# Seven block products for half of two MLP second projections

### What is the reference?

```python
for l in range(L):
    ...
    z = rms_norm_2(h, norm2_g[l])
    h = h + jnp.square(jax.nn.relu(z @ w_mlp1[l])) @ w_mlp2[l]
return rms_norm_2(h, final_norm_g)
```

### What does the change do?

The first half of each MLP (16 hidden tiles) is now two passes of 8 tiles each, `stage_mlp_fast`. In a pass the first part computes 8 hidden tiles as before, and besides them sums and differences of their token halves and of tile halves on GpSimd, split into high and low parts by ScalarE and VectorE. The second part takes the 1024x1024 piece of `w_mlp2` in four pairs of units; each pair is a 2x2 block matrix of blocks of 512 x 128, and `x` gets its product from seven block products (the Winograd form of Strassen's scheme) with 256 tokens each, 4 x 3 matmuls per product, 28 products per pass. Four sums of weight blocks per pair (128x512 each) are made on GpSimd; ScalarE and VectorE split each of the 28 left factors (128x512); VectorE and GpSimd combine the seven results in PSUM into `x`. The order of the weight units in HBM traffic, the counters of units and the waits at the boundaries follow. The second half of each MLP is as before.

The diff, cut to its core:

```diff
-            for name in ("in2", "out2", "mlp1a", "mlp2a", "mlp1b", "mlp2b"):
-                add(f"{name}_{layer}")
+            add(f"in2_{layer}")
+            add(f"out2_{layer}")
+            for q in range(2):
+                units.extend(t_w[f"mlp1a_{layer}"][KD * q:KD * (q + 1)])
+                units.extend(t_w[f"mlp2a_{layer}"][q::2])
+            add(f"mlp1b_{layer}")
+            add(f"mlp2b_{layer}")
...
+        def ring_free(n):
+
+            if fast_place(n) is None:
+                return lo_ok.sem, normal_number(n)
+            f, i = fast_place(n)
+            return signals["fast_lo"].count(28 * f + 7 * (i // 2) + 6 + i % 2)
+
+        def slot_free(n):
+
+            if fast_place(n) is None:
+                return unit_used.sem, normal_number(n)
+            f, i = fast_place(n)
+            return signals["fast_done"].count(28 * f + (26 if i == KD - 2 else 28))
 
...
+        def fast_tiles(s):
+
+            return (sb(s, "fast_g", 4, 3, LAT // 2), sb(s, "fast_h", 2, 5, LAT // 2),
+                    (sbr(s, "fast_g_hi", 4, 2, LAT // 2), sbr(s, "fast_g_lo", 4, 2, LAT // 2)),
+                    (sbr(s, "fast_h_hi", 4, 5, LAT // 2), sbr(s, "fast_h_lo", 4, 5, LAT // 2)),
+                    sb(s, "fast_relu", 2, LAT), sb(s, "fast_s", 4, 4 * P), sb(s, "fast_x1", 2, LAT // 2),
+                    sb(s, "fast_u2", 2, LAT // 2), sb(s, "fast_u3", 2, LAT // 2))
+
+        def stage_mlp_fast(z, x, rstd, tiles, sums_of_squares=None):
+
+            g_f, h_f, g, h, r, s_w, x1, u2, u3 = tiles
...
+            A11, A12, A21, A22 = range(4)
+            S1, S2, S4, S3 = range(4)
+            OF_RAW = {0: A11, 2: A12, 6: A22}
+            OF_SUM = {1: S1, 3: S4, 4: S2, 5: S3}
+            INDEX = {s: i for i, s in OF_SUM.items()}
+            BANK = (0, 2, 5, 6, 1, 3, 4)
+
...
+            def source(i):
+
+                p, j = divmod(i, 7)
+                return raw(p, OF_RAW[j]) if j in OF_RAW else s_w[:, OF_SUM[j], :]
+
+            def fast_high(act, i):
+
+                p, j = divmod(i, 7)
+                if j in OF_RAW:
+                    landed(act, p, OF_RAW[j])
+                else:
+                    after(act, fast_pre, 16 * f + 4 * p + OF_SUM[j] + 1)
+                if i < 4:
+                    act.wait_ge(*slot_free(first - 2 + i // 2))
+                else:
+                    after(act, fast_done, 28 * f + i - 3)
+                nc.scalar.copy(half_slot(w_hi, i), source(i)).then_inc(*fast_hi.one())
+
+            def fast_low(dve, i):
+
+                after(dve, fast_hi, 28 * f + i + 1)
+                nc.vector.tensor_tensor(half_slot(w_lo, i), source(i), as_f32(half_slot(w_hi, i)),
+                                        ALU.subtract).then_inc(*fast_lo.one())
+
+            def weight_sum(pool, p, which):
+
+                landed(pool, p, A11)
+                landed(pool, p, A21)
+                after(pool, fast_pre, 16 * f + 4 * p + which)
+                after(pool, fast_lo, 28 * f + 7 * (p - 1) + INDEX[which] + 1)
+                a, b, op = {S1: (raw(p, A21), raw(p, A22), ALU.add), S2: (s_w[:, S1, :], raw(p, A11), ALU.subtract),
+                            S4: (raw(p, A12), s_w[:, S2, :], ALU.subtract),
+                            S3: (raw(p, A11), raw(p, A21), ALU.subtract)}[which]
+                nc.gpsimd.tensor_tensor(s_w[:, which, :], a, b, op).then_inc(*fast_pre.one())
+
+            with stage_block() as block:
+                @block.sync
+                def _(sp):
+                    stream_weights(sp, KD, beyond=-1)
+
+                @block.gpsimd
+                def _(pool):
+                    for n in range(KD):
+                        k = n % 4
+                        pool.wait_ge(*squared.at(n + 1))
+                        if n < 4:
+                            nc.gpsimd.tensor_tensor(g_f[:, k, 1, :], g_f[:, k, 2, :], g_f[:, k, 0, :],
+                                                    ALU.subtract).then_inc(*made_t.one())
+                            continue
+                        b = h_f[:, k % 2]
+                        nc.gpsimd.tensor_tensor(b[:, 2, :], b[:, 1, :], g_f[:, k, 1, :],
+                                                ALU.subtract).then_inc(*made_t.one())
+                        nc.gpsimd.tensor_tensor(b[:, 3, :], b[:, 1, :], g_f[:, k, 2, :],
+                                                ALU.subtract).then_inc(*made_t.one())
+                        pool.wait_ge(*made_t.at(4 + 3 * k + 1))
+                        nc.gpsimd.tensor_tensor(b[:, 4, :], b[:, 0, :], b[:, 2, :],
+                                                ALU.subtract).then_inc(*made_t.one())
+                        for which in ((S1,), (S2,), (S4, S3), ())[k]:
+                            weight_sum(pool, 0, which)
+
+                @block.tensor
+                def _(pe):
+                    for n in range(KD):
+                        w = unit(pe)
+                        pe.wait_ge(*evac.at(n - 3))
+                        if n < 4:
+                            after(pe, *((fast_x1, 4 * f) if n == 0 else (fast_post, 28 * f)))
+                        mm = product_of_norm(pe, w, z, ps[:, 0, :], 1 - KD, sums_of_squares) if fresh and n == 0 \
+                            else product(pe, w, z, ps[:, n % 4, :], LAT)
+                        mm.then_inc(*unit_used.one())
+
+                @block.scalar
+                def _(act):
+                    split_hi(act, 1)
+                    if fresh:
+                        root_of_sum(act, 4, rstd[:], root_ok, 1)
+                    for n in range(KD):
+                        k = n % 4
+                        act.wait_ge(*unit_used.at(n + 1))
+                        split_hi(act, n + 2)
+                        for i in (0, 1) if n == 6 else (2,) if n == 7 else ():
+                            fast_high(act, i)
+                        if n < 4:
+                            act.wait_ge(*made_t.at(n + 1))
+                            nc.scalar.copy(g[0][:, k], g_f[:, k, 0:2, :]).then_inc(*high.one())
+                        else:
+                            act.wait_ge(*squared.at(n + 1))
+                            nc.scalar.copy(h[0][:, k, 0:2, :], h_f[:, k % 2, 0:2, :]).then_inc(*high.one())
+                            if n == 7:
+                                fast_high(act, 3)
+                            act.wait_ge(*made_t.at(4 + 3 * (k + 1)))
+                            nc.scalar.copy(h[0][:, k, 2:5, :], h_f[:, k % 2, 2:5, :]).then_inc(*high.one())
+
+                @block.vector
+                def _(dve):
+                    def low_of_sums(k):
+                        dve.wait_ge(*high.at(4 + 2 * (k + 1)))
+                        nc.vector.tensor_tensor(h[1][:, k, 2:5, :], h_f[:, k % 2, 2:5, :], as_f32(h[0][:, k, 2:5, :]),
+                                                ALU.subtract).then_inc(*low.one())
+
+                    split_lo(dve, 1)
+                    if fresh:
+                        dve.wait_ge(*root_ok.at(1))
+                        nc.vector.reciprocal(rstd[:], rstd[:]).then_inc(*rs_ok.one())
+                        dve.wait_ge(*rs_ok.at(1))
+                    for n in range(KD):
+                        k = n % 4
+                        split_lo(dve, n + 2)
+                        for i in (0, 1) if n == 6 else ():
+                            fast_low(dve, i)
+                        dve.wait_ge(*unit_used.at(n + 1))
+                        nc.vector.scalar_tensor_tensor(out=r[:, n % 2, :], in0=ps[:, n % 4, :], scalar=0.0,
+                                                       in1=rstd[:], op0=ALU.max,
+                                                       op1=ALU.mult).then_inc(*evac.one())
+                        dve.wait_ge(*evac.at(n + 1))
+                        halves = r[:, n % 2, :].rearrange("p (v c) -> p v c", v=2)
+                        dst = g_f[:, k, 0:3:2, :] if n < 4 else h_f[:, k % 2, 0:2, :]
+                        nc.vector.tensor_tensor(dst, halves, halves, ALU.mult).then_inc(*squared.one())
+                        if n == 7:
+                            fast_low(dve, 2)
+                        if n > 4:
+                            low_of_sums(k - 1)
+                        if n < 4:
+                            dve.wait_ge(*high.at(n + 1))
+                            nc.vector.tensor_tensor(g[1][:, k], g_f[:, k, 0:2, :], as_f32(g[0][:, k]),
+                                                    ALU.subtract).then_inc(*low.one())
+                        else:
+                            dve.wait_ge(*high.at(4 + 2 * k + 1))
+                            nc.vector.tensor_tensor(h[1][:, k, 0:2, :], h_f[:, k % 2, 0:2, :], as_f32(h[0][:, k, 0:2, :]),
+                                                    ALU.subtract).then_inc(*low.one())
+                    fast_low(dve, 3)
+                    low_of_sums(3)
+            stage_end()
+            at["hi"] = at["lo"] = first + KD
+
```

(158 more changed lines are left out.)

16 lines of the change are left out of this document (14 added, 2 removed).

### What did one profiled run look like?

One profiled execution on the slowest core, in us unless ns is written; L12 is line 12 of the kernel. 1 busy time (PEld: TensorE's weight loads), 2 busy tenths in 40 slices (PEclk: granted clock), 3 DMA queues, 4 the chain that ended last, 5 costly groups with the idle time before them and its releaser, 6 DMA issues.

```text
span 2558.7 us, 45647 instructions
## 1 busy us (share of the span) xinstructions
PE 2501.0 (98%) x19556; PEld 2056.1 (80%) x19556; DVE 1408.1 (55%) x1949; ACT 1014.6 (40%) x1672; POOL 257.1 (10%) x218
## 2 busy tenths in 40 slices
PE   7999999999999999999999999999999999999999
PEld 5766787788988888788888877788888876888887
DVE  4454897546676555566653556553453455552542
ACT  4355775433334223333333437331233357321232
POOL 0300002224320000111111010100001010100001
PEclk9999999969999999999999999999999999999999
DMA  7211210000006665233323221233333211233232
GB/s 283 95 56 58 77 56 26 4 3 4 4 11 237 197 215 164 83 93 96 99 91 99 91 75 50 91 99 99 94 95 99 90 61 62 93 99 97 94 99 74
DMA packets 82761, 231.27 MB, mean 90 GB/s; under 512 B 7808, under 2 KB 26624, under 8 KB 82432
## 3 DMA queue, kind: packets, MB, share of 16 engines
q1 hardware_dynamic: 81696, 226.52, 27.3%
q10 hardware_dynamic: 864, 1.84, 0.2%
HBM read 217.84 MB, written 10.49 MB: 89 GB/s over the span
## 4 chain that ended last, share of the span: by engine, by line
PE 91%; DVE 5%; ACT 2%; issue 1%; DMA 1%; POOL 0%; SPq 0%; POOLq 0%; DVEq 0%; ACTq 0%
PE ps L332 61%; PE ps L2758 6%; PE ps L1677 5%; PE ps L342 3%; PE ps L824 2%; PE ps L1683 1%; PE ps L1702 1%; PE ps L1718 1%; PE ps L813 1%; PE ps L2812 1%; PE ps L2843 1%; PE ps L1952 1%; DVE row_max L854 1%; PE ps L1770 1%; PE ps L1758 1%
## 5 line engine op out<-in xcount | busy, mean ns | idle before, releaser
L313 DVE TENSOR_TENSOR w_lo<-ring,w_hi 128x1024 fp32r<-128x1024 f32 x338 | 416.4, 1232 | 773.6 <-ACT w_hi L300 773.3
L300 ACT CAST w_hi<-ring 128x1024 fp32r<-128x1024 f32 x338 | 353.6, 1046 | 896.3 <-PE ps L332 792.9
L332 PE MATMUL ps<-u_hi,w_hi 128*128 128x512 f32 x864 | 338.0, 391 | 2.5 <-DVE u_lo L2568 2.5
L332 PE MATMUL ps<-u_lo,w_hi 128*128 128x512 f32 x864 | 336.8, 390 | 0.0
L332 PE MATMUL ps<-u_hi,w_lo 128*128 128x512 f32 x864 | 336.7, 390 | 0.0
L332 PE MATMUL ps<-mid_hi,w_hi 128*128 128x512 f32 x672 | 261.4, 389 | 0.0
L332 PE MATMUL ps<-mid_lo,w_hi 128*128 128x512 f32 x672 | 261.4, 389 | 0.0
L332 PE MATMUL ps<-mid_hi,w_lo 128*128 128x512 f32 x672 | 261.4, 389 | 0.0
L332 PEld LDWEIGHTS ps<-u_hi,w_hi 128*128 128x128 f32 x864 | 162.5, 188 | 38.0 <-issue 3.2
L332 PEld LDWEIGHTS ps<-u_hi,w_lo 128*128 128x128 f32 x864 | 162.6, 188 | 33.9
L332 PEld LDWEIGHTS ps<-u_lo,w_hi 128*128 128x128 f32 x864 | 162.6, 188 | 33.9 <-issue 0.5
(11 more groups left out here) (500 smaller groups left out, 4684.0 us busy)
## 6 DMA issues: line engine op xcount, KB each, us to landing
ring<-in_w_up SPq DMA_DIRECT2D x44, 512.0 KB, 3.5
ring<-in_w_in SPq DMA_DIRECT2D x42, 512.0 KB, 3.5
ring<-in_w_merge SPq DMA_DIRECT2D x32, 512.0 KB, 3.7
o_tok<-in_w_mod_rest SPq DMA_DIRECT2D x32, 512.0 KB, 5.2
ring<-in_w_mlp1a SPq DMA_DIRECT2D x32, 512.0 KB, 3.5
ring<-in_w_mlp2a SPq DMA_DIRECT2D x32, 512.0 KB, 3.5
ring<-in_w_mlp1b SPq DMA_DIRECT2D x32, 512.0 KB, 3.5
ring<-in_w_mlp2b SPq DMA_DIRECT2D x32, 512.0 KB, 3.5
```

The source lines that it names most:

```text
L300: nc.scalar.copy(w_hi[:, slot, 0:width], ring[:, n % RING, 0:width]).then_inc(*hi_ok.one())
L313: nc.vector.tensor_tensor(w_lo[:, slot, 0:width], ring[:, n % RING, 0:width], as_f32(w_hi[:, slot, 0:width]), ALU.subtract).then_inc(*lo_o ...
L332: mm = nc.tensor.matmul(dst[:, a:b], w[wi][:, k * P:(k + 1) * P], src[xi][:, k0 + k, a:b], start=start and k == wi == xi == 0, stop=stop a ...
```

### How long did it take before?

| what | value |
| --- | --- |
| time, median of 3 runs | 2544.77 us (2544.43 to 2545.21) |
| profiled execution: its time, and its span in the trace | 2560.53 us, 2558.7 us |
| mean granted clock, share of full speed | 0.985 |
| busy share: PE, PEld, DVE, ACT, POOL | 98%, 80%, 55%, 40%, 10% |
| chain that ended last, by engine | PE 91%, DVE 5%, ACT 2%, issue 1%, DMA 1% |
| chain, line 332 (`product`) | 61% |
| 2300 to 2350 us: PE busy, matmuls, granted clock | 50.00 us, 223, 1.00 |
| 2536 to 2550 us: PE busy, matmuls, granted clock | 13.94 us, 117, 1.00 |

### What happened to the run time?

The edit cost 1.8% of the run time.

The changed kernel takes 2596.35 us (median of 4 runs, 2581.75 to 2605.06) against 2544.62 us (median of 4, 2544.43 to 2545.21). The ratio is 1.0175, with a 95% interval from 1.0136 to 1.0214: it is slower, by about 45 us by this ratio and by 51.7 us between the medians. The profiled execution took 2589.16 us, its span is 2587.3 us.

A forecast was written before the change was run, and what follows sets the result against it. The prediction took TensorE as the bound in both MLPs. A saving of 12.3 us less about 5 us for the starts of the second parts gave 7 us off, so 2537.5 us, range 2532.5 to 2545.

The forecast's parts named there:

- TensorE's saving: Per MLP pass, 336 matmuls of 256 columns (40.5 us) replace eight units (43.5 us): 3.1 us saved, 12.3 us for four.
- Both fit, with little to spare: In the products, VectorE needs 1.1 us of 1.45 us each, GpSimd 7.8 us of 10.1 us per pair; both keep up.
- The start of a second part: After a pass's last hidden tile, products 2 to 5 come late by 1.0 to 1.5 us; about 5 us for four.
- The strongest way to the other side: VectorE and GpSimd slow each other, or a chain doesn't close: 0.15 us per product, 17 us, about 2555 us; slower 0.12.
- The other half of this rival: The chain from finished product through ScalarE and VectorE to the fourth next doesn't close; same 17 us, slower given 0.12.

### Why was the prediction wrong?

Forecast were 2537.5 us, 7 us less than before, in a range of 2532.5 to 2545 us, and 0.65 for faster. Measured are 2596.35 us, 45 us (by the ratio) to 52 us (by the medians) more than before, outside the range. In the traces the changed half of an MLP, from the first relu of its first half to the first relu of its second, took 174.0 us before and 194.8 us after, in both layers: 41.5 us in all. It holds two passes. "Later pairs" are the second to fourth pair of weight units in a pass.

**The main cause is that VectorE and GpSimd slow each other when both read two operands from the on-chip memory (SBUF).** In the second part of the first pass, 53.6 us long, VectorE is busy for 46.1 us and GpSimd for 42.4 us. VectorE's subtraction of 512 columns takes 0.69 us by itself and 1.22 us in the median beside GpSimd's sums; GpSimd's sum of 256 columns takes 0.74 us by itself and 1.06 to 1.24 us in the mean. When VectorE's subtractions were cut to two columns, one of them took 0.15 us while GpSimd idled, and 1.13 us beside a GpSimd sum, ending 0.02 us after that sum: an operation waits for the other engine's to end. When GpSimd's operations were replaced by fills that keep it as busy but read nothing, VectorE's subtraction took 0.69 us again and the changed half of an MLP 179.4 instead of 194.8 us: 15.4 us per layer, 31 us of the kernel (34 us, if the second passes, free of the fill of spare buffers, are taken for all four). The Trainium skill, page "SBUF — State Buffer", section "Who interferes with whom", says that a VectorE instruction with two SBUF inputs contends with a GpSimd instruction that reads SBUF, not with one that only writes it. The measurements agree with both halves: 1.22 us beside sums that read, 0.69 us beside fills that only write.

**The second cause is GpSimd's place in an in-order chain.** Each of the tiles 4 to 7 needs three sums on GpSimd, ScalarE's queue waits for them before it splits the next weights, and VectorE's relu waits behind that split. With GpSimd's work cut to two columns everywhere the half took 170.0 us; with the fills 179.4 us. So 9.4 us per layer, 18 to 19 us of the kernel, are lost even without the mutual slowing, all of it before and in the first pair of each pass. This alone turns the sign: with the fills the half is still 5.4 us above the 174.0 us of before, and that kernel took 2562.6 us where the kernel before took 2549.9 us (one run each). Moving one of ScalarE's copies a tile later won 4.1 us per layer in the changed kernel.

The steps of the prediction, one by one:

- *TensorE's saving, 12.3 us for four passes (a unit of 512 columns at 5.44 us, a matmul of 256 columns at 0.120 us).* Right. With GpSimd's work cut away the later pairs took 10.08 us, which is 84 matmuls at 0.120 us, and the half took 170.0 us against 174.0 us before. That is 8 us for two layers, and 10.4 us by the second passes (84.4 against 87.0 us each), in which the starts cost 0.5 us each; together 12 us, as computed.
- *"Both fit, with little to spare": VectorE 1.1 us per product of 1.45 us, GpSimd 7.8 us of work per pair of 10.1 us.* **This is the step that failed: the overlap of the two engines was put at no cost.** Each was priced from rows in which the other didn't slow it (0.69 us and 1.29 us), and the two were then taken side by side. Alone the prices hold nearly (0.69 us, and 8.2 us of GpSimd per pair: four weight sums with means of 1.29, 1.29, 1.30 and 1.40 us and four additions of 0.74 us). Together GpSimd has 10.1 us of work per pair (1.32 twice, 1.38, 1.74, three times 1.06, and 1.12 us), and the pairs took 11.1 to 11.7 us while it had work for a next pair. Removing GpSimd's work in the second part alone brought the later pairs to 10.08 us. Over the whole kernel the term put at nothing is 31 to 34 us.
- *The start of a second part, "1.0 to 1.5 us in all", with products 2 to 5 late.* **This term failed too.** The place was right and the size wrong by a factor of 7 to 10: the first pair of the first pass took 19.99 instead of 10.1 us. With GpSimd's work cut away it took 10.60 us in the second pass, so that VectorE's and ScalarE's work alone costs 0.5 us, less than counted. The count left out GpSimd's three sums per tile: 3.3 us in the trace, 2.2 us with VectorE quiet. It began from a relu that starts when the last tile's sums are ready; it started 3.8 us later. Without the mutual slowing, with the fills, this term is 18 to 19 us for four passes, besides the 2 us of VectorE and ScalarE; 5 us were forecast.
- *The strongest way to the other side: the two engines slow each other, 0.15 us per product, 17 us, about 2555 us.* The mechanism was named and is the one that came true, but it was held for the unlikely one, and 31 to 34 us were lost to it. It was priced as a steady loss of 0.15 us per product. For the later pairs that is what it was: 33.6 us instead of 30.2 us for 21 products, 0.16 us each, 13 to 14 us for four passes. The other 17 to 21 us came before and in the first pairs, where nothing hides them, and the sum had no such term. The other half of this rival, that the chain from a finished product through ScalarE and VectorE to the fourth next doesn't close, is out: without GpSimd's work the later pairs took their 10.08 us.

A third, smaller item is TensorE's clock. In the first pass TensorE idles for 4.30 us before the third of the seven products. After this gap the matmuls are 0.213 us apart instead of 0.120 us: by the granted clock in the profile TensorE was at 1.2 instead of 2.4 GHz for a while in each of the four passes (mean 0.90 over the first pass's second part). Some 30 matmuls at the slower pace, each 0.093 us late, make 2.8 us in that pass, a part of its loss; in all four passes 84 matmuls follow the one before at that pace, which is 8 us. Where no gap was over 1.22 us, with GpSimd's work of the first part cut, the granted clock stayed at 1.00 in all four passes, so the fall came with the gaps; what share of it belongs to which cause wasn't separated. The four executions of the changed kernel, 2581.75, 2589.16, 2603.53 and 2605.06 us, had mean granted clocks of 0.989, 0.985, 0.978 and 0.979; what share of this spread the passes have wasn't measured.

How the 41.5 us of the trace divide: 31 to 34 us mutual slowing, 18 to 19 us GpSimd's own time in the chain, less 8 to 10 us that the products save. The clock's part is inside the first two. The two shares rest on one run with the fills, whose two layers agree within 0.3 us.

### What carries over to other kernels?

Before work is moved to GpSimd, look whether its operations and VectorE's both read two operands from SBUF; if so, don't lay them side by side, and take neither's duration from a stretch in which the other is idle. The sum of such operations is the bound to plan by: here 8.2 us of GpSimd and 4.8 us of VectorE (seven subtractions of 0.69 us) against a pair of 10.1 us. The pairs took 11.1 to 11.7 us, between TensorE's 10.1 us and the sum of 13.0 us. A saving on the bounding engine is worth only what the start of each new stage leaves of it: here 3 us per pass were saved, and a new in-order chain over three engines cost 4.4 us per pass by itself and 13 us with the mutual slowing. Cutting an engine's operations to two columns, with all waits kept, is a cheap way to see what its time is worth, and a fill in their place tells its time from what it does to its neighbour.

### What did the runs show of the hardware?

- Beside GpSimd's sums, VectorE's operations with two SBUF operands grow (512 columns from 0.69 to 1.2 us, 768 columns from 0.95 to 2.03 us), while its additions with one operand in PSUM keep their 0.41 us for 256 columns even when GpSimd is busy throughout (0.405 to 0.409 us beside GpSimd and without it). An operation of GpSimd of 256 columns took up to 1.44 us, about its own 0.73 us and VectorE's 0.69 us one after the other. An operation of two columns on either engine, 0.15 to 0.19 us by itself, takes up to 1.13 us (VectorE) or 0.91 us (GpSimd) when it starts while the other engine is in an operation with two SBUF operands, and in the cases shown ends 0.02 to 0.05 us after that one. The same section of the Trainium skill says that a VectorE instruction with at most one SBUF input, outside the two-port modes, does not contend with GpSimd; the 0.41 us agree.
- A fill on GpSimd of 835 or 1470 columns, which reads nothing, left VectorE's two-operand subtraction of 512 columns at 0.68 to 0.694 us in all of its 64 instances.
- A matmul of 256 columns with a weight load of its own goes every 0.120 us at full clock for 84 matmuls on end, 6% more per column than 24 matmuls of 512 columns in 5.44 us.
